# Split-weight experts of a two-layer trunk on one core: a new order inside the expert step, and GpSimd for half of the up weights' low part

**Profiler page.** The page is one execution under the profiler, slowest core; times in us unless marked ns, Lnnn a source line. Parts: engine busy times, 40 slices in busy tenths (PEclk is TensorE's granted clock), DMA queues, the critical chain, the costliest instruction groups (busy, mean ns, idle before and its releaser), DMA issues.

```text
span 1063.5 us, 10402 instructions
## 1 busy us (share of the span) xinstructions
PE 856.0 (80%) x3928; PEld 618.2 (58%) x3928; DVE 549.7 (52%) x764; ACT 475.2 (45%) x696; POOL 247.0 (23%) x160
## 2 busy tenths in 40 slices
PE   4899976798788888894499998756897488889980
PEld 4666644586566666571377895533685355667650
DVE  1768888423465556542600006886424665555625
ACT  4446656523235455554412226654423244446531
POOL 2523334310202111112624430022310201112111
PEclk8999987999889899997599999875999698989995
DMA  7222521025237788968125231000017257779826
GB/s 267 79 80 87 213 94 63 21 107 210 97 120 283 280 297 309 345 256 318 31 79 198 83 111 44 1 1 1 21 40 275 67 215 277 287 285 345 340 103 238
DMA packets 35667, 174.58 MB, mean 164 GB/s; under 512 B 8320, under 2 KB 10016, under 8 KB 19360
## 3 DMA queue, kind: packets, MB, share of 16 engines
q1 hardware_dynamic: 23600, 152.10, 38.5%
q0 software_dynamic: 9984, 19.13, 5.0%
q10 hardware_dynamic: 2032, 2.67, 0.8%
HBM read 164.82 MB, written 24.25 MB: 178 GB/s over the span
## 4 chain that ended last, share of the span: by engine, by line
PE 53%; DVE 23%; DMA 8%; ACT 7%; issue 6%; POOL 3%; SPq 1%; DVEq 0%; ACTq 0%; POOLq 0%; PEldq 0%
PE ps L1420 27%; PE ps L1673 11%; PE ps L1601 8%; DVE expw_low L1019 3%; PE ps L1635 3%; DMA expw<-in_experts 3%; DMA ring<-in_units 2%; DVE xs_all L1090 2%; DVE small L1118 1%; DMA arena<-expert_rows 1%; DVE xs_all L1197 1%; DVE small L1330 1%; PE ps L1432 1%; ACT arena_low L636 1%; ACT ring_high L636 1%
## 5 line engine op out<-in xcount | busy, mean ns | idle before, releaser
L478 POOL TENSOR_TENSOR ring_low<-ring,ring_high 128x2048 fp32r<-128x2048 f32 (+1 forms) x27 | 117.9, 4369 | 185.3 <-ACT ring_high L656 185.3
L1420 PE MATMUL ps<-expw,memT 128*128 128x512 f32 x256 | 125.2, 636 | 2.5 <-ACT memT L874 2.5
L1420 PE MATMUL ps<-expw_low,ring_high 128*96 128x512 f32 (+1 forms) x256 | 105.9, 414 | 11.9 <-issue 8.0
L516 POOL DMA_INDIRECT expert_rows<-arena,small x32 | 32.0, 999 | 330.2 <-ACT arena L881 330.2
L1019 DVE TENSOR_TENSOR expw_low<-expw,arena_low 128x2048 fp32r<-128x2048 f32 x24 | 59.7, 2521 | 89.3 <-ACT arena_low L636 89.3
L1420 PE MATMUL ps<-hnT_low,ring_high 128*96 128x512 f32 (+1 forms) x256 | 101.1, 395 | 0.0
L1420 PE MATMUL ps<-expw_low,ring_low 128*96 128x512 f32 (+1 forms) x256 | 101.0, 395 | 0.0
L656 ACT ACTIVATE ring_high<-ring 128x2048 fp32r<-128x2048 f32 (+1 forms) x27 | 48.0, 1781 | 81.5 <-DMA ring<-in_units 80.1
L1673 PE MATMUL ps<-ring_high,arena_low 128*128 128x512 f32 x240 | 80.6, 404 | 4.4 <-DVE arena_low L1228 3.4
L1420 PEld LDWEIGHTS ps<-expw,memT 128*128 128x128 f32 x256 | 50.8, 209 | 55.1 <-issue 54.9
L1673 PE MATMUL ps<-arena_low 128*128 128x512 f32 x192 | 65.5, 413 | 9.9 <-DVE arena_low L1228 8.6
(11 more groups left out here) (239 smaller groups left out, 1840.8 us busy)
## 6 DMA issues: line engine op xcount, KB each, us to landing
expw<-in_experts SPq DMA_DIRECT2D x76, 1024.0 KB, 7.7
ring<-in_units SPq DMA_DIRECT2D x31, 1024.0 KB, 4.8
ring<-in_experts SPq DMA_DIRECT2D x20, 1024.0 KB, 11.0
arena<-expert_rows SPq DMA_DIRECT2D x16, 512.0 KB, 7.6
xs_rows<-xs_all SPq DMA_DIRECT2D x8, 512.0 KB, 9.1
h<-in_x SPq DMA_DIRECT2D x4, 512.0 KB, 10.2
out<-xs_all SPq DMA_DIRECT2D x4, 512.0 KB, 2.6
bias_rows<-hnT ACTq DMA_DIRECT2D x6, 192.0 KB, 2.7
```

Of the source, the lines that this page charges most:

```text
L478: pool.tensor_tensor(part(ring_lo, n), part(ring, n), part(ring_hi, n).bitcast(F32), ALU.subtract).then_inc(unit_lo, 1)
L516: pool.indirect_dma_start(y_d, bass.IndirectOffsetOnAxis(ap=dsti[:, e:e + 1], axis=0), ysb[e % 2], None, bounds_check=2 * T - 1, oob_is_er ...
L1420: ins = mm(dst, lhsT, rhs, start=(k == 0), stop=(k == len(pairs) - 1))
```

**Old kernel.**

| what | before |
|---|---|
| median of three runs | 1061.28 us |
| the profiled execution: its time, its span | 1065.22 us, 1063.5 us |
| TensorE, VectorE, ScalarE, GpSimd busy | 856.0, 549.7, 475.2, 247.0 us |
| mean granted clock of TensorE | 0.896 |
| up products of layer 0, of layer 1 (first to last start) | 294.2 to 477.5 us, to 1024.1 us at the end of layer 1 |
| VectorE, low part of one half (128x2048), 64 in all | median 2.28 to 2.32 us |
| GpSimd, the same subtraction for other weights (L478), 27 in all | 3.43, 4.60 and 5.53 us (lowest, median, highest) |
| up loads (L371), issue to landing | 4.7, 10.7 and 16.9 us (lowest, median, highest) |
| share of the chain that ended last | PE 53%, DVE 23%, DMA 8%, ACT 7% |

**Reference program.**

```python
def hier_moe(h, w_group, w_router, w1, w3, w2):
    t = h.reshape(B * S, D)                                   # 512 x 1024
    g_idx = jnp.argmax((t @ w_group), axis=-1)                # 1 of 4 groups
    e_in = ...                                                # logits of that group's 4 experts
    top_v, top_i = lax.top_k(e_in, 2)
    w = jax.nn.softmax(top_v, axis=-1) * g_w
    gates = ...                                               # (512, 16), two entries a row
    a = jnp.einsum('td,edf->tef', t, w1)                      # w1, w3: 16 x 1024 x 256
    u = jnp.einsum('td,edf->tef', t, w3)
    hid = jax.nn.silu(a) * u * gates[:, :, None]
    y = jnp.einsum('tef,efd->td', hid, w2)                    # w2: 16 x 256 x 1024
```

**Change tried.** In the load queue the up weights of an expert go ahead of the down weights of the expert two before (they followed the up weights of the expert one before). On TensorE the slot products move from right behind the up product to behind the down product; on VectorE the comparisons move behind the hidden values and the token rows. On ScalarE the high part of the up weights moves ahead of the store of the down product's result. GpSimd makes the low part of the second half of the up weights, VectorE keeps the first; TensorE waits for each half by a semaphore of its own. GpSimd scatters the rows of expert e-2 in its round e.

```diff
@@ SP
                 for e in range(SLOTS, NE):
                     sp.wait_ge(e_up, e - SLOTS + 1 + NE * L)
                     load_up(L, e)
-                    load_down(L, e - 1)
+                    if e >= 4:
+                        load_down(L, e - 2)
+                load_down(L, NE - 2)
                 load_down(L, NE - 1)
@@ GpSimd
+            def up_low_part(L, e):
+                pool.wait_ge(up_high, 2 * e + 2 + 2 * NE * L)
+                pool.tensor_tensor(up_lo[e % SLOTS][1], up_raw[e % SLOTS][1], up_hi[e % SLOTS][1].bitcast(F32),
+                                   ALU.subtract).then_inc(up_low[1], 1)
+
             def expert_rows(L):
                 pool.wait_ge(xs_out, 16 * NT + 16 * NT * L)
                 for e in range(NT):
                     gather(L, e)
-                for e in range(NE):
+                for e in range(NE + 2):
+                    if e + 1 < NE:
+                        up_low_part(L, e + 1)
                     if e + NT < NE:
                         gather(L, e + NT)
-                    scatter(L, e)
+                    if e >= 2:
+                        scatter(L, e - 2)
@@ GpSimd, ahead of powers(2) and of powers(4)
+            up_low_part(0, 0)
+            up_low_part(1, 0)
@@ ScalarE, experts_act
                     if e + 1 < NE:
                         rows(e + 1)
-                    if e >= 1:
-                        result(e - 1)
                     turned(e)
                     if e + 2 < NE:
                         up_high_part(L, e + 2)
+                    if e >= 1:
+                        result(e - 1)
@@ VectorE
             def up_low_part(L, e):
-                for half in range(2):
-                    dve.wait_ge(up_high, 2 * e + half + 1 + 2 * NE * L)
-                    dve.tensor_tensor(up_lo[e % SLOTS][half], ...).then_inc(up_low, 1)
+                dve.wait_ge(up_high, 2 * e + 1 + 2 * NE * L)
+                dve.tensor_tensor(up_lo[e % SLOTS][0], ...).then_inc(up_low[0], 1)
...
                     if e + 1 < NE:
                         up_low_part(L, e + 1)
-                    if soon is not None:
-                        hot_pair(L, soon)
                     hidden_of(e)
                     if e + 1 < NE:
                         rows(e + 1)
                     if soon is not None:
+                        hot_pair(L, soon)
                         row_numbers(L, soon, 0)
@@ TensorE
-                            pe.wait_ge(up_low, 2 * e + 1 + n // (len(pairs) // 2) + 2 * NE * L)
+                            pe.wait_ge(up_low[n // (len(pairs) // 2)], e + 1 + NE * L)
...
                     up(e)
+                    if e + 1 < NE:
+                        turn(e + 1)
+                    if e >= 1:
+                        down(e - 1)
                     if soon is not None:
                         pe.wait_ge(r_idxi, soon // 2 + NE // 2 * L)
                         slot_tokens(L, soon, 0)
                         slot_tokens(L, soon + 1, 2)
-                    if e + 1 < NE:
-                        turn(e + 1)
-                    if e >= 1:
-                        down(e - 1)
                     turn_h(e)
```

More of the change, by code:

```diff
@@ L281, in build @@
         up_full = [[sem(f"up_full{s}{h}") for h in range(2)] for s in range(SLOTS)]
-        up_high, up_low = sem("up_high"), sem("up_low")
+        up_high, up_low = sem("up_high"), [sem("up_low0"), sem("up_low1")]
         down_full = [sem("down_full0"), sem("down_full1")]
@@ L1015, in up_low_part @@
             def up_low_part(L, e):
-                for half in range(2):
-                    dve.wait_ge(up_high, 2 * e + half + 1 + 2 * NE * L)
-                    dve.tensor_tensor(up_lo[e % SLOTS][half], up_raw[e % SLOTS][half], up_hi[e % SLOTS][half].bitcast(F32),
-                                      ALU.subtract).then_inc(up_low, 1)
+                dve.wait_ge(up_high, 2 * e + 1 + 2 * NE * L)
+                dve.tensor_tensor(up_lo[e % SLOTS][0], up_raw[e % SLOTS][0], up_hi[e % SLOTS][0].bitcast(F32),
+                                  ALU.subtract).then_inc(up_low[0], 1)
             def mean_square(n, t):
```

**After the run.** Run time went down by 3.5%.

The changed kernel takes 1024.00 us (median of 4, 1022.59 to 1025.79), the kernel before 1060.77 us beside it (1060.24 to 1061.83): a ratio of 0.9653, 95% interval 0.9636 to 0.9671. The forecast was 1030 us, with a range of 1017 to 1046. The profiled executions have spans of 1063.5 and 1022.3 us.

What follows compares the result with a forecast made beforehand. TensorE was taken to bound the expert steps, with DMA the limit behind it. Terms: 24 + 10 - 3 - 3 = 28 us less, a little more for the first step: 31 us, or 1030 us, range 1017 to 1046.

Steps and rivals of the forecast that it cites:

- the new place of the slot lists: Expert steps with lists: TensorE's waits for the ranks' comparison, about 24 us over both layers, go; 3 us of wait stay.
- The clock: Stretches with holes: granted clock 0.83 against 1.00 without; drops cost about 15 us over both layers, 10 of them come back.
- Late weights: Expert weight loads: sixteen steps at a 10 us pace need all of DMA; 3 us allowed for late weights.
- The first step: First expert step, where VectorE is late too: a little more gain, taking the sum from 28 us to 31 us.
- VectorE's relief of 2.3 us a step: Each expert step: VectorE gives 2.3 us to GpSimd, whose 4.6 us subtraction fits a 10 us step; comparison hides behind down product.
- a rival in which VectorE's traffic slows GpSimd's half until each up product waits for it: Up products: GpSimd's half comes last; 2 us in 30 steps cancels the gain, near 1075 us with lower clock; slower 0.07.

**Why the prediction was right, and which steps of it missed.**

The main cause of the gain is the new place of the slot lists. Before, TensorE stood 2.75 us in each of the even steps 2 to 8 until VectorE, busy with 4.5 us of low parts, had compared the ranks; now the comparison runs under the down product. With this move alone the kernel took 1035.4 us, a ratio of 0.971; with everything but this move 1075.9 us, a ratio of 1.011 (the kernel before is 1 in these ratios, the changed kernel 0.963 to 0.965). The forecast named this cause and sized it at 24 us less 3 us that would be left. The traces show 22 us over the eight even steps 2 to 8 (3.0 us of waits each before, 0.3 us now).

**The clock: right in kind, too small.** The forecast put the drops of the clock at 15 us, an estimate that it did not work out, and counted 10 us of them back. The eight even steps got 38.3 us shorter, and 22 us of it are idle time; the other 16 us are busy time of TensorE (99.5 us before, 83.1 us after, for the same products). The granted clock was 0.79 to 0.89 in seven of these steps before, and 1.00 in all of them after; it was 1.00 in all of them too where the lists alone were moved. With everything changed but the lists, TensorE stood 4.15 us in such a step: behind that hole the down product took 5.33 us, and 3.60 us elsewhere, and the 20 us stretch around it had a granted clock of 0.83, between the two levels of 1.2 and 2.4 GHz. Not each hole does it: behind the one of 2.75 us in step 8 of layer 0 in the kernel before (at 402.85), the down product took 3.60 us.

**Late weights: the wrong sign.** The forecast allowed 3 us of new waits for DMA. The new order of loads took away old ones: the steps 9 to 15, with no lists at all, are 6.2 us shorter, and ScalarE waits for no up weights. It was also what kept the faster pace up: with the old order put back into the changed kernel it took 1035.9 us, a ratio of 0.972 against 0.963 to 0.965, and steps of 12.75 us appeared among those of 10.7. Before, an up load stood in the queue behind a down load that waited for a buffer: it was issued 4.9 us after the up product's end (413.5 to 418.4), and is issued 0.2 us after it now (373.4 to 373.6).

**The first step: the wrong sign.** The forecast hoped for a little gain there. It became 3.3 to 3.4 us longer in each layer: the comparison now waits for the rows of the next step, which wait for their turn behind the first up product, and no down product exists yet to hide it; TensorE stands 3.06 us. In the kernel before, the products of that step ran without such a wait, so it was better off in the old place. Two runs bear this out: in layer 0 this step took 9.6 us before, 9.7 us in the changed kernel with all lists in their old place, and 12.8 us in the kernel before with the lists alone moved. A kernel with the first step alone put back was not tried.

**GpSimd's half: not needed.** The forecast let VectorE's relief of 2.3 us a step be part of how the comparison is hidden. Without that half the kernel took 1023.6 us, a ratio of 0.961 (0.958 to 0.964), against 0.963 (0.959 to 0.967) with it. The forecast named a rival in which VectorE's traffic slows GpSimd's half until each up product waits for it. The collision is real, but it struck the other engine: in the steps of the changed kernel no up product waited for GpSimd's half (4.85 us at the median, 4.52 us in the one that had begun ahead of VectorE's), and it was VectorE that was held up. With the lists in their old place and everything else changed, the comparison fell into GpSimd's subtraction and took 5.61 us instead of 1.28, and the kernel became slower than before. In the changed kernel the same pair meets only the last 0.37 us of the subtraction (1.52 us at 345.31 and at 386.72), since the move of the lists puts it almost behind it. So the two parts of the change are not independent: GpSimd's half, the new loads and ScalarE's new order, without the move of the lists, lost 1%. That the loss comes from the collision is read from that trace; the same kernel without GpSimd's half was not run.

The terms as they came out, by the traces: holes -22, clock -16, steps 9 to 15 -6, first step +7, step 1 -2, outside the experts -2, in all -41 us between two profiled executions; the medians differ by 37 us. The forecast's 31 us were too small by the clock and by the loads, and too large by the first step. That the two terms with the wrong sign did no more harm is luck: late weights (-3 us) and the first step (+3 us) cancelled in the forecast, and in the traces what stood in their place (6 us gained, 7 us lost) nearly cancelled as well. ScalarE's new order was no term of the forecast. With its old order, and no half on GpSimd, the ratio was 0.967 (0.963 to 0.971) against 0.961 with the new one; the intervals overlap a little, but in the traces the old order makes each of the eight even steps 0.7 us longer, 5.8 us in all. So some 6 us of the gain hang on it.

**What to carry to other kernels.**

Before taking work off an engine that makes another wait, look whether the waited-for result can be asked for later: a product that nobody needs soon belongs behind the longest independent piece of work, and the loads of what is needed first belong ahead of those whose buffer isn't free yet. After such a move the next limits show at once (here up weights that come late, and ScalarE's store ahead of what VectorE waits for): the lists alone gave some 29 us, and with the new order of the loads and of ScalarE's work it was some 40 us. And before giving GpSimd an elementwise operation with two inputs in SBUF, look at what VectorE does at that moment, in the order after the change, not in the one before.

**What the runs showed of the hardware.**

VectorE made almost no headway with an operation of two SBUF inputs while GpSimd ran a subtraction that had begun before it. One case is the comparison with the lists in their old place (5.61 us, 4.47 us of them beside GpSimd, 1.28 us alone): it ended 1.14 us after GpSimd's subtraction did. The shorter meetings agree: in the changed kernel (1.52 us) and in the one with the old order of loads (2.49 us) it ended 1.15 us after. The other case is the low half in the first step of the changed kernel, whose timeline is this:

```profile
289.20 4.52 POOL L524 TENSOR_TENSOR expw_low<-expw,ring_high 128x2048 fp32r<-128x2048 f32 x1 [7.34 <-ACT ring_high L649]
...
291.20 4.67 DVE L1031 TENSOR_TENSOR expw_low<-expw,ring_high 128x2048 fp32r<-128x2048 f32 x1
```

It took 4.67 us instead of 2.29; the overlap is 293.72 - 291.20 = 2.52 us, about the 2.38 us that it took longer. The kernel before had such a case already: its first low half (from 222.69) took 5.03 us beside another subtraction of GpSimd's (220.93 to 225.56), and 2.29 us at the median. Operations with one input in PSUM were not held up: the hidden values took 0.42 us beside GpSimd's subtraction (374.06 and 374.58 in the changed kernel, with GpSimd busy from 372.23 to 377.08) as without it, and the low part of the rows 1.23 us.

The Trainium skill, page "SBUF — State Buffer", section "Who interferes with whom", says that a VectorE instruction with two SBUF inputs contends with a GpSimd instruction that reads SBUF, that this contention is an exclusive lock, and that the order of issue decides which of the two is blocked. The traces agree for the pairs above, in which GpSimd came first. They agree the other way round too: in the step shown first, VectorE's half (380.39 to 382.68) came first, and GpSimd's subtraction, begun 0.44 us before that one's end, took 4.85 us, where one that came first took 4.52 us (the one at 289.20).
